# Token projections of two layers: two weight blocks per matmul, in tile groups by chunks of two k

**Profile.** One profiled execution on the slowest core, in us unless ns is written; L12 is line 12 of the kernel. 1 busy time (PEld: TensorE's weight loads), 2 busy tenths in 40 slices (PEclk: granted clock), 3 DMA queues, 4 the chain that ended last, 5 costly groups with the idle time before them and its releaser, 6 DMA issues.

```text
span 3064.8 us, 47759 instructions
## 1 busy us (share of the span) xinstructions
PE 2911.5 (95%) x17540; PEld 2508.7 (82%) x17540; DVE 1622.3 (53%) x3106; ACT 1161.2 (38%) x2101; POOL 1069.8 (35%) x690
## 2 busy tenths in 40 slices
PE   7999998999999999999999999999999987789999
PEld 6689866778888888888999988997897986678887
DVE  3899838343222232313029278982212959988861
ACT  3311264242212211213124356772322635557750
POOL 2223020432222235662225433444331544332335
PEclk9999998999999999999999999999999999999999
DMA  4123331431111113442297444313335863131223
GB/s 144 60 98 126 109 78 29 138 117 49 48 48 48 48 55 91 137 164 82 93 211 227 118 109 101 83 58 125 135 138 180 239 163 72 49 76 35 72 88 129
DMA packets 219514, 319.44 MB, mean 104 GB/s; under 512 B 81286, under 2 KB 163078, under 8 KB 217174
## 3 DMA queue, kind: packets, MB, share of 16 engines
q1 hardware_dynamic: 184774, 273.10, 30.0%
q10 hardware_dynamic: 33360, 39.98, 3.8%
q0 software_dynamic: 1216, 4.20, 0.5%
HBM read 225.76 MB, written 91.47 MB: 104 GB/s over the span
## 4 chain that ended last, share of the span: by engine, by line
PE 70%; DVE 9%; issue 3%; ACT 1%; POOL 1%; SPq 0%; DMA 0%; DVEq 0%; POOLq 0%; ACTq 0%; PEldq 0%
PE psum L2575 16%; PE psum L530 15%; PE psum L2356 8%; PE psum L2778 8%; PE psum L1085 4%; PE psum L1116 4%; PE psum L1096 3%; PE psum L794 3%; DVE arena L3195 3%; PE psum L772 2%; PE psum L783 2%; DVE diff L1475 1%; PE psum L1390 1%; PE psum L1367 1%; DVE arena L3184 1%
## 5 line engine op out<-in xcount | busy, mean ns | idle before, releaser
L2575 PE MATMUL psum<-parts_ffn 128*128 128x512 f32 x2112 | 482.0, 391 | 3.8 <-DVE parts_ffn L2532 3.8
L2575 PEld LDWEIGHTS psum<-parts_ffn 128*128 128x128 f32 x2112 | 398.2, 189 | 87.2 <-issue 2.2
L530 PE MATMUL psum<-parts_even,parts_ffn 128*128 128x256 f32 x2496 | 305.0, 285 | 3.0 <-DVE parts_ffn L2919 1.8
L530 PEld LDWEIGHTS psum<-parts_even,parts_ffn 128*128 128x128 f32 x2496 | 302.8, 193 | 3.4 <-DVE parts_ffn L2919 2.0
L2645 DVE SCALAR_TENSOR_TENSOR arena<-psum,arena 128x1023 f32<-128x1023 f32 x88 | 112.9, 1283 | 328.2 <-ACT arena L2629 322.0
L530 PE MATMUL psum<-parts_odd 128*128 128x248 f32 x2304 | 270.5, 280 | 2.7 <-DVE parts_odd L2532 1.8
L530 PEld LDWEIGHTS psum<-parts_odd 128*128 128x128 f32 x2304 | 268.3, 190 | 3.8 <-DVE parts_odd L2532 2.0
L576 ACT ACTIVATE arena<-psum 128x256 f32<-128x256 f32 (+2 forms) x240 | 87.5, 375 | 392.5 <-PE psum L530 388.7
L444 PE MATMUL psum<-parts_mixer 128*128 128x512 f32 x912 | 210.2, 391 | 0.3 <-DVE parts_mixer L287 0.3
L444 PEld LDWEIGHTS psum<-parts_mixer 128*128 128x128 f32 x912 | 170.7, 188 | 35.8 <-DVE parts_mixer L287 0.5
L2102 DVE TENSOR_SCALAR_CACHE_REDUCE choose_flags<-arena,choose_bits 128x384 uint8<-128x384 f32 (+2 forms) x198 | 174.3, 942 | 1.2
(11 more groups left out here) (370 smaller groups left out, 5889.5 us busy)
## 6 DMA issues: line engine op xcount, KB each, us to landing
arena<-ffn_up_b SPq DMA_DIRECT2D x44, 512.0 KB, 3.2
arena<-ffn_down_k SPq DMA_DIRECT2D x44, 512.0 KB, 3.7
arena<-x SPq DMA_DIRECT2D x8, 2048.0 KB, 8.7
arena<-w_in_e SPq DMA_DIRECT2D x13, 1024.0 KB, 6.7
e_tokens<-arena ACTq DMA_DIRECT2D x26, 512.0 KB, 3.1
x<-arena SPq DMA_DIRECT2D x24, 512.0 KB, 3.7
arena<-w_in_o SPq DMA_DIRECT2D x12, 992.0 KB, 6.6
o_tokens<-arena ACTq DMA_DIRECT2D x24, 496.0 KB, 3.0
```

What stands on the lines that cost most here:

```text
L530: last = pe.matmul(self.bank(t), self.hT[:, a, k, t * P:(t + 1) * P], self.weights.parts[:, self.weights.slot(s), b, k, :], start=(k, a, b ...
L2575: last = pe.matmul(self.core.psum[:, 4 * u + 2 * s + h, :], parts[:, s, a, k, :], self.hT[:, b, k, h * HALF:(h + 1) * HALF], start=(k, a, ...
```

**Timings so far.**

- time, median of 3: 3068.51 us
- profiled execution: 3066.51 us, span 3064.8 us
- TensorE matmul busy: 2911.5 us, 95%
- VectorE, ScalarE, GpSimd busy: 53%, 38%, 35%
- 256-column matmuls of the even layer (line 530): 2496, first and last at 1412.1 and 1731.5 us
- 248-column matmuls of the odd layer (line 530): 2304, first and last at 2176.9 and 2516.4 us
- 1590 to 1660 us (tok3b): TensorE busy 69.19 us, VectorE 65.94 of 70
- 2390 to 2460 us (tok4b): TensorE busy 66.88 us, VectorE 67.39 of 70

**Reference program.**

```python
def even_layer(x, norm, w_in, gq_a, gk_a, rpb, gq_b, gk_b, w_out, ang_row, ang_col):
    ...
    h = rmsnorm_2(x, norm)
    qa, ka, va, qb, kb, vb, gate = _split(h @ w_in, SPLIT_E)
    qa = rmsnorm_2(qa.reshape(B, S, H_A, D_HEAD), gq_a)
    ...
    oa = neighbourhood_attention(qa, ka, va, rpb)
    ...
    qb = jnp.concatenate([rotate(qb[..., :half], ang_row), rotate(qb[..., half:], ang_col)], -1)
    ...
    ob = attend_blocks(qb, kb, vb, D_HEAD ** -0.5)
    o = jnp.concatenate([oa.reshape(B, S, -1), ob.reshape(B, S, -1)], -1) * jax.nn.silu(gate)
    return o @ w_out

def odd_layer(x, norm, w_in, g_cq, w_cq_b, g_ckv, w_ckv_b, gq_c, gk_c, gq_d, gk_d, ...):
    ...
    h = rmsnorm_2(x, norm)
    cq, ckv, kpe, qd, kd, vd, gate = _split(h @ w_in, SPLIT_O)
    q = (rmsnorm_2(cq, g_cq) @ w_cq_b).reshape(B, S, H_C, C_NOPE + C_ROPE)
    kv = (rmsnorm_2(ckv, g_ckv) @ w_ckv_b).reshape(B, S, H_C, C_NOPE + C_V)
    ...
    qc = rmsnorm_2(q, gq_c)
    ...
    oc = attend_blocks(qc, kc, v_c, (C_NOPE + C_ROPE) ** -0.5)
    qd = rmsnorm_2(qd.reshape(B, S, H_D, 2, D_HEAD), gq_d)
    ...
    od = diff_attend_blocks(qd[:, :, :, 0], qd[:, :, :, 1], kd[:, :, :, 0], kd[:, :, :, 1],
                            vd, lam, D_HEAD ** -0.5)
    ...
    return o @ w_out

def second_block(x, ...):
    x = x + even_layer(x, ...)
    x = x + odd_layer(x, ...)
    return x
```

**Change tried.**

`ProjectPairs` takes the place of `ProjectTokens` in the four projections: one matmul multiplies a part of `hT` by two weight blocks side by side, 512 or 496 columns. Tiles go in groups of as many as there are banks (4, or 2 in tok4b), and within a group by chunks of two k, every tile of the group before the next chunk. The seventh block of tok3a and, by `last_apart`, the two last blocks of tok4b are multiplied one at a time. `SplitPairs` loads and splits a pair in four chunks; a chunk is split again once the last group is through with it, and no second pair of parts is held. The first projections wait for rows of `hT` as they come (`wait_rows`) where they waited for the half. In the interleaved stage a step is 8 units of a pair; ScalarE does a step's squares, roots and copies of transposes first, and then takes out the tiles that end in it, 512 or 496 columns in one copy.

```diff
+class SplitPairs:
+
+
+    CHUNKS, EACH = 4, KT // 4
...
+    def load(self, sp, p, c):
+        if p:
+            sp.wait_ge(self.low_ready, self.CHUNKS * (p - 1) + c + 1)
+        else:
+            hold(sp, self.chunk_after(c))
+        size = self.EACH * self.width
+        src = self.w[2 * p:2 * p + self.slots(p), :, c * size:(c + 1) * size].rearrange("s p f -> p s f")
+        sp.dma_start(self.raw_chunk(p, c), src).then_inc(self.loaded[c], 16)
+
+    def load_first(self, sp):
+        hold(sp, self.after)
+        for c in range(self.CHUNKS):
+            self.load(sp, 0, c)
+
+    def split(self, pool, p, c, freed):
+        raw = self.raw_chunk(p, c)
+        high, low = (self.parts[:, 0:self.slots(p), part, self.EACH * c:self.EACH * (c + 1)].rearrange("p s k f -> p s (k f)") for part in range(2))
+        pool.wait_ge(self.loaded[c], 16 * p + 16)
+        hold(pool, freed(p - 1, c) if p else self.parts_chunk_after(c))
+        pool.tensor_copy(high, raw).then_inc(self.high_ready, 1)
+        pool.wait_ge(self.high_ready, self.CHUNKS * p + c + 1)
+        pool.tensor_tensor(low, raw, high.bitcast(F32), ALU.subtract).then_inc(self.low_ready, 1)
+
+
+class ProjectPairs(Stage):
...
+        self.subs = [(p, 0, self.weights.slots(p)) for p in range(self.weights.passes)]
+        if last_apart:
+            p = self.subs.pop()[0]
+            self.subs += [(p, 0, 1), (p, 1, 1)]
+        self.N = len(self.subs)
+        self.last_sub = {p: j for j, (p, _, _) in enumerate(self.subs)}
...
+    def stored_tile(self, t):
+        return [(self.stored[t // 2 % 2], 16 * (2 * (self.N - 1) + t // 4 + 1))]
+
+    def freed(self, p, c):
+
+        j = self.last_sub[p]
+        if c == self.weights.CHUNKS - 1:
+            return [(self.tiled, TT * (j + 1))]
+        return [(self.used, (self.weights.CHUNKS - 1) * p + c + 1)]
+
+    def last_freed(self, c):
+        return self.freed(self.weights.passes - 1, c)
+
+    def units(self):
+        B = len(self.banks)
+        return [(j, c, t) for j in range(self.N) for g in range(0, TT, B) for c in range(self.weights.CHUNKS) for t in range(g, g + B)]
...
+    def multiply(self, pe, j, c, t):
+
+        B, (p, s, n) = len(self.banks), self.subs[j]
+        if s == 0 and t == 0:
+            pe.wait_ge(self.weights.low_ready, self.weights.CHUNKS * p + c + 1)
+        if c == 0 and TT * j + t >= B:
+            pe.wait_ge(self.act_out, TT * j + t - B + 1)
+        if j == 0 and self.rows_ready is not None:
+            self.wait_rows(pe, c, t)
+        parts = self.weights.parts
+        for k in range(self.weights.EACH * c, self.weights.EACH * (c + 1)):
+            for a, b in PRODUCTS:
+                w = parts[:, :, b, k, :] if n > 1 else parts[:, s, b, k, :]
+                last = pe.matmul(self.bank(t, n), self.hT[:, a, k, t * P:(t + 1) * P], w, start=(k, a, b) == (0, 0, 0), stop=(k, a) == (KT - 1, 1))
+        if c == self.weights.CHUNKS - 1:
+            last.then_inc(self.tiled, 1)
+        elif t == TT - 1 and j == self.last_sub[p]:
+            last.then_inc(self.used, 1)
+
+    def wait_rows(self, pe, c, t):
+
+        if t < 4:
+            pe.wait_ge(self.rows_ready, max(self.weights.EACH * (c + 1), t + 1))
+        elif t == 4:
+            pe.wait_ge(self.rows_ready, KT + self.weights.EACH * (c + 1))
+
+    def tensor(self, pe):
+        hold(pe, self.after)
+        for n, (j, c, t) in enumerate(self.units()):
+            self.multiply(pe, j, c, t)
+            if self.between is not None and n in (10, 13):
+                self.between(pe, 4 if n == 10 else 6)
...
+    def take_out(self, act, j, t):
+        p, s, n = self.subs[j]
+        u, d, w, first = TT * j + t, TT // 2 * j + t // 2, n * self.width, (2 * p + s) * self.width
+        h = d % 2
+        stage = self.stage[:, h, :, 0:w]
+        if self.front_stage is not None and d == 0:
+            stage = self.front_stage
+        if t % 2 == 0 and d >= 2:
+            act.wait_ge(self.stored[h], 16 * (d // 2))
+        act.wait_ge(self.tiled, u + 1)
+        plain = min(max(self.gates_from - first, 0), w)
+        bank = self.core.psum[:, self.banks[t % len(self.banks)], :]
+        for a, b, function in ((0, plain, ACT.Copy), (plain, w, ACT.Silu)):
+            if a < b:
+                last = act.activation(stage[:, t % 2, a:b], bank[:, a:b], function)
+        last.then_inc(self.act_out, 1)
+        if t % 2:
+            act.wait_ge(self.act_out, u + 1)
+            columns = self.out[t - 1:t + 1, :, first:first + w]
+            act.dma_start(columns.rearrange("t p c -> p t c"), stage).then_inc(self.stored[h], 16)
...
 class OutNorm(Stage):
...
         self.order(act, drain, finish, part)
         for k in range(KT):
-            if k in (0, 4) and self.take_next is not None:
-                for at in (1,) if k == 0 else (2, 3):
-                    self.take_next(act, at)
+            if k == 4 and self.take_next is not None:
+                self.take_next(act)
             part(act, 1, k)
...
 class ProjectAndPrepare(Stage):
...
+        self.units, n = [], 0
+        for j, c, t in project.units():
+            slots = project.subs[j][2]
+            if int(n) == len(self.units):
+                self.units.append([])
+            self.units[-1].append((j, c, t))
+            n += slots / 16
+        self.steps = len(self.units)
+        assert self.steps >= TT + lag and project.weights.passes == 3
+        self.split_at = {n: [(p, c) for p in (1, 2) for c in range(4) if 4 * p - 2 + ((c + 1) // 2 if lag == 2 else 1) == n] for n in range(self.steps)}
...
-        weights.start_gpsimd(pool)
-        weights.split(pool, 0, 0)
+        project, weights, prep = self.project, self.project.weights, self.prep
+        hold(pool, weights.parts_after)
+        for c in range(4):
+            weights.split(pool, 0, c, project.freed)
         for n in range(self.steps):
             if n == 1:
                 prep.clear(pool)
             if self.lag == 2 and 0 <= n - 1 < TT:
                 prep.rotate(pool, n - 1)
-            if n % 2 == 0 and n // 2 + 1 < self.project.blocks:
-                if n == 0:
-                    hold(pool, weights.second_after)
-                weights.split(pool, *divmod(n // 2 + 1, 2))
+            for p, c in self.split_at[n]:
+                weights.split(pool, p, c, project.freed)
             if self.lag == 3 and 0 <= n - 1 < TT:
                 prep.rotate(pool, n - 1)
...
-            if m == 3 and self.lag == 2:
-                prep.square(act, 0)
-            project.take_out(act, *unit)
-        (prep.root if self.lag == 2 else prep.square)(act, 0)
-        for n in range(1, self.steps):
+        for n in range(self.steps):
             if self.lag == 2 and n < TT:
                 prep.square(act, n)
             if 0 <= n - self.lag < TT:
                 prep.scalar_take_out(act, n - self.lag)
-            for m, unit in enumerate(self.units(n)):
-                project.take_out(act, *unit)
-                if self.lag == 2 and m == 0 and n < TT:
-                    prep.root(act, n)
-                if self.lag == 3 and m == 1 and n - 1 < TT:
+            if self.lag == 2 and n < TT:
+                prep.root(act, n)
+            if self.lag == 3:
+                if 0 <= n - 1 < TT:
                     prep.root(act, n - 1)
-                if self.lag == 3 and m == 2 and n < TT:
+                if n < TT:
                     prep.square(act, n)
+            for j, c, t in self.units[n]:
+                if c == 3:
+                    project.take_out(act, j, t)
...
-        project = ProjectTokens(core, "tok3a", a["w_in_e"][0:7], hT, e_tok[:, 0:1792], 7, 256, [], [(down.a_low, FT + 2), (down.a_high, FT + 2)],
-                                [(down.summed, TT)], stage_place=raw_at - 2048)
+        project = ProjectPairs(core, "tok3a", a["w_in_e"][0:7], hT, e_tok[:, 0:1792], 7, 256, [], [(down.a_low, FT + 2), (down.a_high, FT + 2)],
+                               [(down.summed, TT)], stage_place=raw_at - 2048)
         after_a = core.top
-        project.after, project.second_half, project.between = down.half_done, down.done[1:], down.turn_second
-        project.first_apart = project.opened_before = True
-        down.open_next, down.take_next = project.start_scalar, project.take_front
...
-        rest = ProjectTokens(core, "tok3b", a["w_in_e"][7:13], hT, e_tok[:, 1792:3328], 6, 256, first.taken_out,
-                             first.weights.raw_free(), first.multiplied[1:], stage_place=core.words - 2048)
-        rest.weights.exchanged, rest.weights.second_after = True, first.multiplied[:1]
+        rest = ProjectPairs(core, "tok3b", a["w_in_e"][7:13], hT, e_tok[:, 1792:3328], 6, 256, first.taken_out, [], [], stage_place=core.words - 2048)
+        rest.weights.chunk_after, rest.weights.parts_chunk_after = first.weights.raw_chunk_free, first.last_freed
...
```

(146 more changed lines are left out.)

5 lines of the change are left out of this document (removed).

**Predicted.** TensorE was taken to bound the even layer's projections and tok4a; 13.6 (even matmuls) + 6.2 (tok4a) + 4.4 (earlier starts) - 2 (hand-over) = 22 us off 3068.5, predicting 3046 us, range 3035 to 3057.

**Effect.** About level: a run takes 0.35% more time than it did.

The changed kernel takes 3083.44 us (median of 16 runs, 3077.29 to 3094.18) against 3072.07 us for the kernel before beside it (16 runs, 3068.25 to 3079.41): ratio 1.0035, 95% interval 1.0025 to 1.0044. It is slower by about 11 us; 22 us less were forecast. The profiled execution took 3086.96 us.

A forecast was written before the change was run, and what follows sets the result against it.

The forecast's parts named there:

- The gain of the even layer: Even layer's projections: 1152 wide matmuls, each 11.8 ns less than two narrow ones, 13.6 us; front start 2.2 us more.
- the 2 us taken off: Hand-over to tok3b: first transposes came only just in time at 1605.12 and shorter steps arrive earlier, so 2 us less gain.
- nothing expected for TensorE: tok4b: VectorE's normalizing releases the last transposes at 2491.75, and the same 22 us of matmuls still follow; no gain.
- Wide matmuls in the odd layer: Odd layer: 496 columns take about 219 to 221 ns, 10 to 11 less per pair; 6.2 us over tok4a's 576 pairs.
- The earlier start on the first two k in tok3a and tok4a: Fronts: starting on the first two k closes 2.2 us after the last transposes, about as much in the odd layer; 4.4 us.
- The way to lose that the prediction named: Tiles taken out late behind squares and roots: TensorE waits some 1 us at about 36 group boundaries, about 3082 us; slower 0.04.
- VectorE's slow tiles beside GpSimd's splits: tok4b: splits in clumps may shift VectorE's slow tiles by a few us either way; zero in the sum.

**Why the prediction was wrong.**

**The main cause.** The wide matmuls save time, but the new order of waits made two hand-overs late, and they cost more. Forecast were gains of 13.8 us up to the last even projection matmul and 8.4 in the odd layer; the profiles show losses of 2.5 and 7.3, which is 32.0 of the 33.4 us between the forecast and the medians. One hand-over is a 3.8 MB store of the bias table, 37 to 40 us in flight: SyncE issues in order, and the change puts four loads, each waiting for a split, ahead of that store. It began 6.2 us later, counted from the last feed-forward matmul, and tok3a ended 9.4 us earlier, so it began 16.6 us ahead of tok3a's end where that had been 32.2. It then shared the DMA engines with the last stores of tok3a and the first loads of the head preparation, and TensorE idled 6.27 and 8.81 us. (Stores as slow did not stop TensorE before, when the staging tiles held eight tiles of tokens where the last block now has four; no run tells the two parts of the first wait from each other.) With only that store moved ahead of the loads (and the memset that it needs ahead of GpSimd's last splits) the stretch from the last feed-forward matmul to the last even projection matmul took 313.8 us in place of 329.8 (327.3 before the change), and the kernel 3067.3 us in place of 3083.4. The other hand-over is ScalarE's order in tok4b, where finished tiles wait in two PSUM banks behind a root that waits for VectorE. With two tiles taken out ahead of one root the kernel took 3072.0 us; with tok4b alone put back 3067.1 us. With the store and the two tiles moved together it took 3055.6 us, 14.6 us under the kernel before (ratio 0.9951, 0.9932 to 0.9969).

**The gain of the even layer (13.6 us from the matmuls, 2.2 at the front, less 2 for the hand-over): the matmuls right, the hand-over wrong.** 144 wide matmuls took 32.91 us against 34.79 for 288 narrow ones, 13.1 ns per pair where 11.8 were forecast. The forecast net was 13.8 us; with the store early the stretch is 13.5 us shorter than before. The step that failed is the 2 us taken off because the first transposes "came only just in time". It priced TensorE's earlier arrival alone, and did not ask which transfers lie there, nor what the chunked loads push back in the queue that issues them. That stretch came out 2.5 us longer than before, 16.0 worse than with the store early (329.2 and 325.9 us in two more profiles with the late store, so 12 to 16 worse). The waits also cost clock: over 1582 to 1592 us, behind the 6.27 us of idle, the granted clock was 0.69 (1.00 over the first 10 us of tok3b with the store early), so part of the stretch ran at 1.2 in place of 2.4 GHz, and 96 matmuls took 24.78 us where they take 22.08 without that idle.

**tok4b (nothing expected for TensorE, since VectorE releases the last transposes and the same 22 us follow): wrong, it lost 12.9 us (174.0 from its first matmul to its last, 161.0 before).** The last block, still multiplied alone, did keep its time (22.7 us). But VectorE no longer released the last transposes: GpSimd's last rotation ended at 2495.3 us and TensorE came to them at 2506.2, 11.0 us later. It had stood 15.3 us in four waits for ScalarE's copies, the longest 9.29. The slack of the old order was a unit of 24 matmuls between one tile's end and the next use of its bank; in groups of two tiles by chunks it is 6 matmuls, and the copies of a whole step now follow a root and a square.

**Wide matmuls in the odd layer (10 to 11 ns per pair, 6.2 us in tok4a): right in kind, mis-sized.** tok4a's stream of 492 matmuls took 110.76 us, 225.1 ns each, and 984 narrow ones had taken 112.91 us, 114.7 each: 4.4 ns per pair, 2.5 us for the 576 pairs. Scaling the 512-column time by columns, which gave 219 to 221 ns, was the error.

**The earlier start on the first two k in tok3a and tok4a (4.4 us): right in kind, 3.0 us.** From the start of the last transposes to the first projection matmul went 2.84 and 2.85 us before, 1.60 and 1.09 after.

**The way to lose that the prediction named (copies behind squares and roots, 1 us at each of 36 group boundaries, 3082 us).** The time is close and the mechanism is the odd layer's, but not its spread: four boundaries of tok4b carry it, and in the even layer it was the store; that the time agrees so well is luck. It was given too small a chance, since tok4b's slack had been counted from VectorE alone.

**VectorE's slow tiles beside GpSimd's splits, now in clumps (zero in the sum): right.** Before, four tiles of 32 normalizing instructions took about 11.4 us for 6.9, 18.0 more in all; now two take 15.48 and 16.15, 17.8 more in all. The sum stayed, but one lump of 9.3 us is what the root, and so the banks, waited for.

**What to carry to other kernels.**

A stage that gets shorter moves its end towards the transfers that used to be over by then, and a load cut into pieces that each wait for a consumer holds back what stands behind it in the issuing queue: list both, since one large store 16 us nearer to the hand-over cost about as much here (12 to 16 us) as the stage's faster matmuls won (15.1, 13.1 ns for each of 1152 pairs). When engine work is regrouped, compare for every buffer the time from its last write to its next use, before and after, with what its emptying engine does in order in between; here it fell from 24 matmuls to 6 while a root and a square moved ahead of the copy. A stage in which two engines are both over 90% busy has no slack to be read off one of them.

**What the runs showed of the hardware.**

A DMA of one queue delays those of another a good deal. Stores of 256 KB on ScalarE's queue landed in 15.4 us while the 3.8 MB store on SyncE's was in flight, and in 5.8 us when they were issued as it ended; an 832 KB load on SyncE's own queue took 15.8 and 4.2, and its issue alone held SyncE 7.39 and 0.35 us. The Trainium skill, "DMA: Bandwidth & Descriptors", section "Queues, rings and completion order", says that the queues of SyncE and ScalarE are rings on the same 16 DMA engines, which take turns between rings packet by packet. The trace agrees that they are shared; it doesn't show the packets' order.

VectorE's multiply with two operands in SBUF slows while GpSimd splits weights: 32 of them took 16.15 us beside four splits in a row and 6.89 alone, as the changed kernel's VectorE shows in order of time:

```profile
2449.36 6.89 DVE L3362 SCALAR_TENSOR_TENSOR arena<-arena 128x96 f32<-128x96 f32 x32
...
2461.76 16.15 DVE L3362 SCALAR_TENSOR_TENSOR arena<-arena 128x96 f32<-128x96 f32 x32
```

The Trainium skill, "SBUF — State Buffer", section "SBUF: two separate sides", says that a VectorE instruction with two SBUF inputs and a GpSimd instruction that reads SBUF lock each other out of a shared pair of ports for a whole instruction. The times agree in kind: 9.3 us more for VectorE beside four splits of about 3.1 us each, and 4.5 more beside one of 5.7 before the change.

The matmul's time didn't follow its columns between 496 and 512: 225.1 ns against 228, while 248 and 256 columns took 114.7 and 119.9. Why 496 gains so little stays open.
